# Up projection of the convolution path in three float32r products instead of one float32 product

**Profiler page.** How to read it: one execution, slowest core, us unless ns; L and a number is a source line. 1 busy time by engine, 2 the same in 40 slices (tenths; PEclk the granted TensorE clock), 3 DMA queues, 4 the chain that set the end, 5 groups by cost and what they waited for, 6 DMA issues and landing times. The chain is left out here.

```text
span 1614.2 us, 24207 instructions
## 1 busy us (share of the span) xinstructions
PE 1450.1 (90%) x9493; PEld 1071.2 (66%) x9493; DVE 664.2 (41%) x1338; ACT 468.0 (29%) x1126; POOL 171.2 (11%) x229
## 2 busy tenths in 40 slices
PE   6999499999997499997995999999999798988977
PEld 5887365656553399776774999886676454755555
DVE  1544334665655632536423231014202564046546
ACT  4111132333331322434322221221002342134433
POOL 4000040303030000000103110100000000000010
PEclk9999689999998799998997999988999899999989
DMA  6110025766777622314924240030232321231121
GB/s 175 53 53 0 6 85 185 230 230 228 230 254 237 252 68 91 120 53 160 311 86 134 90 165 6 5 105 17 97 102 69 96 58 58 53 105 76 39 72 56
DMA packets 92742, 182.01 MB, mean 113 GB/s; under 512 B 10023, under 2 KB 24003, under 8 KB 91427
## 3 DMA queue, kind: packets, MB, share of 16 engines
q1 hardware_dynamic: 89382, 163.76, 30.7%
q0 software_dynamic: 3248, 16.72, 3.2%
HBM read 133.82 MB, written 54.95 MB: 117 GB/s over the span
## 5 line engine op out<-in xcount | busy, mean ns | idle before, releaser
L1934 PE MATMUL ps<-xnT,wring 128*64 128x256 f32 (+1 forms) x1536 | 180.0, 398 | 4.4 <-PEq L2573 3.0
L1934 PEld LDWEIGHTS ps<-xnT,wring 128*64 128x64 f32 x1536 | 126.4, 139 | 58.0 <-issue 7.4
L367 PE MATMUL ps<-xnT,wring 128*128 128x288 f32 (+1 forms) x512 | 122.1, 400 | 1.1 <-PEq L2728 1.1
L962 DVE SCALAR_TENSOR_TENSOR wring<-wring,nbw,ps 128x512 f32<-128x512 f32 x128 | 87.0, 741 | 65.7 <-PE ps L672 65.6
L367 PEld LDWEIGHTS ps<-xnT,wring 128*128 128x128 f32 x512 | 99.0, 195 | 21.2 <-ACT xnT L287 1.2
L2346 ACT ACTIVATE P<-ps,nmx 128x128 f32<-128x128 f32 (+3 forms) x128 | 66.3, 523 | 101.1 <-DVE nmx L2374 100.9
L1307 PE MATMUL ps<-wh,xl 128*128 128x512 f32 x224 | 89.2, 398 | 0.0
L1138 PE MATMUL ps<-xh,wh 128*128 128x256 f32 (+1 forms) x256 | 74.7, 292 | 11.1 <-DVE wl L1171 11.1
L2374 DVE TENSOR_REDUCE nmx<-ps 128x1 f32<-128x128 f32 (+3 forms) x128 | 56.7, 485 | 62.0 <-PE ps L2223 57.3
L1139 PE MATMUL ps<-xl,wh 128*128 128x256 f32 (+1 forms) x256 | 74.2, 290 | 0.0
L1140 PE MATMUL ps<-xh,wl 128*128 128x256 f32 (+1 forms) x256 | 73.8, 288 | 0.0
(11 more groups left out here) (462 smaller groups left out, 2825.8 us busy)
## 6 DMA issues: line engine op xcount, KB each, us to landing
wring<-in_state_C_dram SPq DMA_DIRECT2D x32, 1024.0 KB, 6.2
out_dram<-wring SPq DMA_DIRECT2D x32, 1024.0 KB, 8.1
wring<-in_a_w_up_dram SPq DMA_DIRECT2D x8, 2048.0 KB, 8.6
wring<-in_b_w_in_dram SPq DMA_DIRECT2D x8, 2048.0 KB, 8.6
wring<-in_a_w_down_dram SPq DMA_DIRECT2D x4, 2048.0 KB, 8.5
craw<-in_cache_kv_dram SPq DMA_DIRECT2D x64, 128.0 KB
arena<-in_cache_kv_dram SPq DMA_DIRECT2D x32, 256.0 KB, 3.8
arena<-in_cache_win_dram SPq DMA_DIRECT2D x8, 1024.0 KB, 5.9
```

The lines of the kernel that those rows point to most:

```text
L367: m = pe.matmul(b[:, 0:t1 - t0], w[:, kt, 128 * m4:128 * m4 + 128], k.xnT[:, kt, t0:t1], start=kt == 0, stop=kt == KD - 1)
L962: dve.scalar_tensor_tensor(out=c, in0=c, scalar=nbws[:, h % 2, 2 * S + s:2 * S + s + 1], in1=b[:, :], op0=ALU.mult, op1=ALU.add).then_inc( ...
L1934: m = pe.matmul(b[64 * par:64 * par + 64, 0:t1 - t0], w[:, kt, x:x + DH], k.xnT[:, kt, t0:t1], start=kt == 0, stop=kt == KD - 1)
```

**Timings so far.**

| what | before |
| --- | --- |
| median time of 3 runs | 1610.75 us (1610.01 to 1612.21) |
| time of the profiled execution | 1615.93 us |
| its span in the profile | 1614.2 us |
| PE busy | 1450.1 us, 90% |
| DVE busy | 664.2 us, 41% |
| ACT busy | 468.0 us, 29% |
| POOL busy | 171.2 us, 11% |
| mean granted TensorE clock | 0.941 of full speed |

**Task.**

```python
A_INNER = 2 * D_MODEL          # D_MODEL = 1024
...
h = _rmsnorm(x, norm_pre)
up = h @ w_up                                   # (tokens, 1024) @ (1024, 4096)
xm, z = up[..., :A_INNER], up[..., A_INNER:]
xpad = jnp.concatenate([conv0.astype(xm.dtype), xm], axis=1)
xconv = conv_b + xpad[:, 0:s] * conv_w[0]
for j in range(1, A_CONV):                      # A_CONV = 4
    xconv = xconv + xpad[:, j:j + s] * conv_w[j]
xc = jax.nn.silu(xconv)
conv_new = xpad[:, s:]
```

**Patch.** The activations are kept as an upper part `xuh` (the value written as float32r) and a lower part `xul` (the rest). ScalarE writes the upper part as the rows leave PSUM, VectorE the lower one. The weights of each tile are split in the same way: ScalarE writes the upper part into a ring of three tiles, VectorE writes the rest back over the weights in their own ring. Three tiles are split ahead, and tile `f + 3` is split after tile `f` is copied out and convolved. Each product becomes three: upper by upper, upper by lower, lower by upper. Pool adds the two parts up to `xnT` again once the last product is done, as later stages read it. The tile `tails` is moved to the place of the weights' upper parts.

```diff
@@ stage_norm_in, ScalarE
-            act.activation(k.xnT[:, kt, 0:T], b[:, 0:T], ACT.Copy, scale=k.vecs2[:, kt:kt + 1]).then_inc(free, 1)
+            act.activation(k.xuh[:, kt, 0:T], b[:, 0:T], ACT.Copy, scale=k.vecs2[:, kt:kt + 1]).then_inc(k.xu_high, 1)
+        drained(act, k, "xTs")
+        act.activation(k.xuh[:, :, T:TA], k.xnT[:, :, T:TA], ACT.Copy).then_inc(k.xu_high, 1)
@@ stage_norm_in, VectorE
+        for kt in range(KD):
+            b, free = full_bank(dve, k, ("xT", kt))
+            dve.wait_ge(k.xu_high, kt + 1)
+            dve.scalar_tensor_tensor(out=k.xul[:, kt, 0:T], in0=b[:, 0:T], scalar=k.vecs2[:, kt:kt + 1], in1=k.xuh[:, kt, 0:T],
+                                     op0=ALU.mult, op1=ALU.subtract).then_inc(free, 1)
         b, free = full_bank(dve, k, "xTs")
...
+        dve.wait_ge(k.xu_high, KD + 1)
+        dve.tensor_tensor(k.xul[:, :, T:TA], k.xnT[:, :, T:TA], k.xuh[:, :, T:TA], ALU.subtract).then_inc(k.xu_low, 1)
@@ stage_up
-    tails = sb("tails", [128, FT, 27])
+    tails = nc.alloc_sbuf_tensor_at("tails", [128, FT, 27], F32, offset=TOP - 4 * NWU * KD * 128)
...
+    def whole(eng, f):
+        return chunk(eng, k, CH_UP + f // 4)[:, :, 128 * (f % 4):128 * (f % 4) + 128]
+
+    def low(c):
+        return k.wring_low[:, c % NW, :].rearrange("p (a b) -> p a b", b=512)
+
+    def upper(act, f):
+
+        if f >= NWU:
+            bank, n = k.bank_of[("up", f - NWU, 1)]
+            act.wait_ge(k.bank_full[bank], n)
+        act.activation(k.wuh[:, f % NWU, :, :], whole(act, f), ACT.Copy).then_inc(k.wu_high, 1)
+
+    def lower(dve, f):
+        src = whole(dve, f)
+        dve.wait_ge(k.wu_high, f + 1)
+        dve.tensor_tensor(low(f // 4)[:, :, 128 * (f % 4):128 * (f % 4) + 128], src, k.wuh[:, f % NWU, :, :],
+                          ALU.subtract).then_inc(k.wu_low, 1)
@@ stage_up, TensorE
+        pe.wait_ge(k.xu_low, 1)
...
                     b, full = open_bank(pe, k, ("up", f, hf))
+                    pe.wait_ge(k.wu_low, f + 1)
                     for kt in range(KD):
-                        m = pe.matmul(b[:, 0:t1 - t0], w[:, kt, 128 * m4:128 * m4 + 128], k.xnT[:, kt, t0:t1],
-                                      start=kt == 0, stop=kt == KD - 1)
+                        w_hi, w_lo = k.wuh[:, f % NWU, kt, :], low(c)[:, kt, 128 * m4:128 * m4 + 128]
+                        x_hi, x_lo = k.xuh[:, kt, t0:t1], k.xul[:, kt, t0:t1]
+                        pe.matmul(b[:, 0:t1 - t0], w_hi, x_hi, start=kt == 0, stop=False)
+                        pe.matmul(b[:, 0:t1 - t0], w_hi, x_lo, start=False, stop=False)
+                        m = pe.matmul(b[:, 0:t1 - t0], w_lo, x_hi, start=False, stop=kt == KD - 1)
@@ stage_up, Pool
+        bank, n = k.bank_of[("up", FT - 1, 1)]
+        pool.wait_ge(k.bank_full[bank], n)
+        for kt in range(KD):
+            pool.tensor_tensor(k.xnT[:, kt, 0:T], k.xuh[:, kt, 0:T], k.xul[:, kt, 0:T], ALU.add)
         drained(pool, k, ("tail", 3))
@@ stage_up, ScalarE
+        for f in range(NWU):
+            upper(act, f)
         act.wait_ge(k.pad_clear, 2)
...
+                if f + NWU < FT:
+                    upper(act, f + NWU)
@@ stage_up, VectorE
+        for f in range(NWU):
+            lower(dve, f)
         dve.memset(k.xp[:, :, 0:3], 0.0).then_inc(k.pad_clear, 1)
...
             conv(f)
+            if f + NWU < FT:
+                lower(dve, f + NWU)
```

More of the change, by code:

```diff
@@ L37 @@
 NEG = -1.0e30
+TOP = 229344
+NWU = 3
 EPS = 1e-6
@@ L346, in gate_products @@
             m.then_inc(full, 1)
+        pe.wait_ge(k.xu_low, 1)
         for c in range(4):
-            w = chunk(pe, k, CH_UP + c)
             for m4 in range(4):
@@ L2692, in build @@
         k.rows_read = sem("rows_read")
+        k.xu_high = sem("xu_high")
+        k.xu_low = sem("xu_low")
+        k.wu_high = sem("wu_high")
+        k.wu_low = sem("wu_low")
         k.wr_high = sem("wr_high")
@@ L2727, in build @@
             k.headsel = sb("headsel", [AH, AH, 128], where=mlstm)
+            k.wuh = over(nc, "wuh", [128, NWU, KD, 128], TOP - 4 * (NWU * KD * 128))
+            k.xuh = over(nc, "xuh", [128, KD, TA], TOP - 4 * (NWU * KD * 128 + KD * TA))
+            k.xul = over(nc, "xul", [128, KD, TA], TOP - 4 * (NWU * KD * 128 + 2 * KD * TA))
             with ExitStack() as c:
```

**Outcome.** Run time stayed within half a per cent, down by 0.35%.

| what | before | after |
| --- | --- | --- |
| median time (20 runs each) | 1612.43 us | 1607.36 us |
| lowest to highest | 1608.38 to 1618.21 us | 1601.36 to 1612.28 us |
| profiled execution, its span | 1615.93 us, 1614.2 us | 1607.45 us, 1605.7 us |
| PE busy | 1450.1 us | 1425.3 us |
| DVE busy | 664.2 us | 691.5 us |

The ratio of after to before, taken over all 20 runs of each, is 0.9965, with a 95% interval of 0.9952 to 0.9977: 5.6 us less of 1612.43 us (the medians differ by 5.1 us). That is faster by less than half of what was forecast, and outside the forecast range.

The account below looks back on a forecast made before the run. TensorE was taken to bound the up stage, busy 134.27 of 134.30 us. The terms -22 + 4.5 + 5 + 1 gave -11.5 us, leaned to -12.5, so 1598.5 us, between 1591 and 1604.

Parts of the forecast that it names:

- products, 16 tiles: Up stage: 16 tiles of float32 products, 120.0 us, become float32r ones at 6.11 us a tile, 97.8 us; about -22 us.
- TensorE begins later: Start of the up stage: lower part of the last rows, sample-column split and first weight split come ahead of TensorE; +4.5 us.
- wait ahead of tile 3: Up stage: TensorE waits for copies of 0.9 us, a convolution of 3.1 us and the split of 1.2 us; +5 us.
- wait at the first gate products: Up stage, later tiles: VectorE needs some 4.9 us a tile, under 6.1, and keeps up; 1 us allowed.
- a wait costs its length: Up stage: the two stalls of TensorE were counted as 4.5 and 5 us, with no term for a lower clock.
- Pool's adding up ends behind the tail of the stage, where Pool idles, so it is free: End of the up stage: Pool adds up while otherwise idle; no cost was put in the sum.
- leaned a little further, to -12.5: Whole sum: moved from -11.5 to -12.5 us, since the up stage's earlier tiles were partly slower than 7.50 us.
- The feared case: Up stage: VectorE falls behind at each tile, tiles take 7.5 us or more, total about 1620 us; chance of slower 0.03.

**Why the prediction was wrong.**

The forecast was 1598.5 us (1591 to 1604), 12.3 us under the 1610.75 us measured before; the kernel took 1607.36 us against 1612.43 us (20 runs each), 5.6 us less. The direction was right, the size was not. **The main cause: the forecast priced TensorE's two new waits at their length alone and Pool's adding up at nothing. Behind each wait TensorE's clock was also halved for some 5.5 us (5.1 us of time in all), and Pool's adding up doubled the last convolution on VectorE (3.2 us).** Of the 21 us that the products give back, 3.0 are left where the next stage begins. There the forecast is 8.5 us off: 9.5 us that it had no term for, less about 1 us of wait that did not come.

| term, us | forecast | measured | how it is read |
| --- | --- | --- | --- |
| products, 16 tiles | -22 | -21.3 | what is left of the 7.4 us to the last product; tiles 9 to 11, at full clock, took 22.08 us before (99.35 to 121.43) and 18.10 after (101.45 to 119.55), so 16 tiles save 21.2 |
| TensorE begins later | +4.5 | +3.8 | 26.15 against 22.33 |
| wait ahead of tile 3 | +5 | +5.0 | 5.02 |
| wait at the first gate products | +1 | 0 | no wait there |
| lower clock behind the two waits | none | +5.1 | 20.78 - 18.27 and 8.86 - 6.26 |
| last convolution beside Pool | 0 | +3.2 | 6.28 - 3.08 |
| last gate products, and the rest | 0 | +1.2 | VectorE's wait for them, 5.45 against 4.52, rest 0.3 |
| sum at the next stage | -11.5 | -3.0 | 185.39 against 188.37 |

- **Three float32r products take 6.1 us a tile instead of 7.5.** Right. With no wait near, three tiles take 18.27 us to the end of their last product in the new trace, 6.09 each. The sum was built on a later stage of the same kernel with the same sizes, which is why it held.
- **The late start costs 4.5 us and tile 3 waits 5 us.** Right as waits (3.8 and 5.02 us), and the reason for the second too: VectorE may not convolve until the state rows are turned. When they were turned two tiles earlier the wait vanished and the last products ended at 140.4 us instead of 149.1. Splitting tile 3's weights first, with the state left in place, only moved the wait: 0.74 us at tile 4 and 3.90 us at the gate products, no gain at the last product.
- **The step that failed: a wait costs its length.** Behind idle times of 5.72 and 5.02 us the granted clock was 0.50 and 0.51, the level of 1.2 GHz, for about 5.6 us each; before, tile 0 began after 1.07 us of idle time at a clock of 1.00. With extra products filling the idle time and nothing else changed, tile 0 began at the same time, both stretches ran at 1.00, and the last products ended 5.8 us earlier. The Trainium skill's page "TensorE: Matmul & The Clock Gate" states in its Part 1 that the array's clock is throttled by default and that activity releases it; the trace and this run agree. The sign was in the trace of before, at the very products that the 6.1 us were read from: the z stage began behind a wait of 11.09 us, and its first 2.6 us ran at 0.50.

```profile
552.76 0.58 PE L1138 MATMUL ps<-xh,wh 128*128 128x256 f32 x1 [11.09 <-DVE wl L1171]
...
552.80:555.40 2.60, 2.60 (x12) 2.60 (x13) 2.60 (x3) 2.47 (x3) 0.00 (x0) 0.50 0.00 0
```

- **The second step that failed: Pool's adding up ends behind the tail of the stage, where Pool idles, so it is free.** Pool's time was free, VectorE's was not. From the last product to the end of the convolution TensorE and ScalarE have nothing to hide behind, and in just that stretch the four steps took 6.28 us instead of 3.08. Begun 3.6 us later, behind the convolution, the same adding up cost the stage nothing, and the next stage began 3.3 us earlier. The Trainium skill's "GPSIMD Engine Reference", section "Key points", says that GpSimd shares its SBUF interfaces with VectorE and contends with instructions that have two SBUF inputs or run in a 2-port mode. The trace agrees for the steps with two SBUF inputs (0.81 us, up to 1.69 us beside Pool), and the first step, with one, also went from 0.57 to 1.13 us. The sign was in the trace of before: beside the blocks that Pool makes the three steps with two SBUF inputs took 3.17 us instead of 2.50 (the first step kept 0.57 us there).

```profile
63.07 3.17 DVE L465 SCALAR_TENSOR_TENSOR convt<-arena,vecs,convt 128x568 f32<-128x568 f32 x3
...
60.62 3.32 POOL L163 TENSOR_TENSOR bd<-wraw,mask 128x512 f32<-128x512 f32 x3 [26.21 <-DVE bdt L478]
```

- **The last gate products**, 0.9 us longer, had no term either. They ran at 0.50 throughout with the change; before, their first 1.0 us ran at 1.00 and only then 0.50. The longer wait ahead of them (7.5 against 4.3 us) is not the reason: with Pool's adding up moved back the wait was 4.3 us again, and VectorE still waited 5.44 us for them. Why they started at full clock before stays open.
- **The forecast leaned a little further, to -12.5, as the tiles of before were partly slower than 7.50 us.** They were, but the new ones are as well. Gate products stand ahead of tiles 5, 9 and 13, and behind the first and the last of these groups TensorE's clock was 0.50 for some 3 us in both kernels, with no idle time ahead. The three tiles that follow took 23.7 and 23.6 us there before, against 22.1 us from tile 9 on, and 19.6 us twice against 18.1 with the change. So nothing more was to be gained.
- **The feared case**, VectorE short of time at every tile, did not come: 3.1 us of convolution and 1.2 us of split fit into 6.1 us, and with the state turned early no tile but the first waited.

With all three costs taken away (the state turned two tiles earlier, Pool's adding up behind the convolution, extra products of TensorE in its wait ahead of tile 0) the kernel took 0.9866 of the time before, 21.6 us less (18.2 to 25.0 by the interval). The next stage began 16.9 us earlier there, about what the products give back less the late start (21.3 - 3.8 = 17.5); that the total is also near the -22 of the forecast is luck, as 4.7 us of it came behind the stage.

What stays open is that part: 4.7 us there, and with the change alone the 2.6 us between the 3.0 us of the stage and the 5.6 us of the total. Behind the up stage all these kernels run the same code. From there to the end it took 1425.8 us in the trace before, 1420.3 us with the change, and between 1415.3 and 1423.4 us in the traces of its six variants, so single traces of the same code lie up to 8 us apart, more than either amount. One stretch of it took 153.0 us before and 150.0 us after, at granted clocks of 0.85 and 0.89. One trace of each can't say whether that is chance.

```profile
727.00:880.00 153.00, 120.86 (x586) 92.07 (x584) 65.26 (x118) 50.95 (x93) 17.01 (x29) 0.85 0.52 177
```

```profile
724.80:874.80 150.00, 116.96 (x587) 89.39 (x586) 65.04 (x118) 50.78 (x93) 17.02 (x29) 0.89 0.54 181
```

**What to carry to other kernels.**

Price a new wait of TensorE twice, once for its length and once for what follows it at the lower clock (another stage of the same trace that begins behind a wait may show it), and ask of each idle engine's "free" work what it reads and writes beside the engine that is on the path. When work is added to an engine that waits for an event, move the event, not the order of the work behind it. Start side work on Pool behind the last step of the chain that VectorE must finish, if there is slack later.

**What the runs showed of the hardware that was not expected.**

- An idle time of 5.0 to 5.7 us ahead of float32r products was followed by some 5.6 us at half clock; one of 1.07 us ahead of float32 products and one of 0.70 us ahead of float32r products were not. In one run the same idle time ahead of tile 0 (5.47 us) was followed by a mean clock of 0.72, and in the z stage before, behind 11.09 us of idle time, half clock lasted 2.6 us, so the price of one wait varies.
- Half clock also came without idle time: behind 2.6 us of gate products with 8 columns each, TensorE busy throughout, the next tile's products ran at 0.50 for some 3 us in two of three places, before and after the change.
- Pool's additions of 128 x 512 float32 and VectorE's steps of 128 x 568 with SBUF operands slow each other: the four steps of VectorE from 3.08 to 6.28 us, Pool from 9.83 us (eight, behind the convolution) to 11.57 us. VectorE's copies out of PSUM kept 1.87 to 1.88 us beside the same additions.
